# Hybrid decoder layer: the V projection woven into the QK projection, attention lookahead of three steps at chunk starts, and one bias add per step

## The chip, the cores and the metric

The kernel runs on the 8 cores of one Trainium2 chip. Each core computes one sequence of the batch of 8 by itself (no exchange between cores). The metric is device microseconds of the slowest core.

## What is computed

One layer over x (4096 tokens, width 1024 per core): RMS norm, an input projection into two head groups, and an output projection with the residual.

```python
h = rms_norm(x, norm_gain)
z = h @ w_in                                    # 1024 -> 6144
y_lru = rg_lru(conv4(z_lru)) * silu(g_lru)      # group A: recurrence, 8 blocks of 128
q, k = rms_norm(zq), rms_norm(zk)               # group B: 8 heads, 2 components of 64 each
p_c  = softmax(q_c @ k_c.T / 8 + bias)          # c = 1, 2; causal; T5 bias by distance
att  = (p_1 - lam * p_2) @ v                    # v: 128 wide
y_att = rms_norm(att) * 0.8 * silu(g_att)
out  = x + concat(y_lru, y_att) @ w_out
```

The T5 bias is constant beyond a distance of 128 tokens. The kernel takes that constant out of the softmax, so that only key blocks at or next to the diagonal get a bias add.

## The kernel before

The program is a list of operations, each with its engine, its reads and its writes. Each engine runs its own operations in the order in which they were written; waits on the other engines follow from reads and writes of named resources. One resource is one PSUM bank (`("ps", b)`, 8 banks of 512 fp32 columns). An operation that writes a bank waits until the last readers of that bank are done.

Stages, in order: norm and transpose of x into `xT`; the recurrence (lines 317 to 408; its gate matmuls are L370 and L375, which wait for the DVE copies of L366); then 8 heads; then the output projection (L671). All projections of 128 output rows go through `proj_fm` (L282), 8 matmuls of 512 columns into one bank.

A head runs as follows.

- **V stage** (heads 0 and 4 alone, for four heads each): 32 groups (one per 128 tokens) of 8 matmuls of 512 columns (L473), each copied by DVE into `Vc` (L476). Banks come from `nbank(4)`, 0 to 3 in turn.
- **QK stage**: 16 units, q then k, 8 chunks of 512 tokens each. `ip1` projects into bank b1 (L282) and ACT squares it (L488). `ip2` sums squares by one matmul with a block of ones (L495) into bank b2, ACT takes Ln (L497) and Exp (L499) for the inverse root, and DVE multiplies b1 with it into `qT` or `kT` (L502). The loop writes `ip1` of unit u, then `ip2` of unit u-1. Banks come from `nbank(8)`, all 8 in turn. b1 is held from `ip1` until the multiply of L502.
- **Gate stage**: 8 more projections, tanh (L516) and multiply (L518).
- **Attention**: 144 steps (qc, kb): query chunk qc of 512 queries against key block kb of 128 keys, kb from 0 to 4qc+3. `s_qk` writes the two score matmuls of a step (L534, L536: one component each, on 64 rows each) into one of two pairs of banks (0 and 1, or 2 and 3), DVE adds the bias on steps with kb >= 4qc-1 (L545, one add per component), and ACT takes the exponential of both components in one instruction into a buffer `pt` (L550, three buffers). `s_pv` multiplies a step's `pt` with `Vc` (L565, up to 8 matmuls of 129 columns) and accumulates in banks 4 to 6 over the whole chunk.
- **Chunk tail**: when a chunk's last `s_pv` is written, `tail1` follows: DVE copies banks 4 to 6 out (L576, three copies) and normalizes (L578 to L588). 8 steps later `tail2` follows (ACT L594, L596; DVE L599), 5 steps after that `tail3` (4 PE transposes L610, DVE L615, store).

The order of attention is a loop over i: `s_qk(i)`, then tails that are due, then `s_pv(i - 2)`. So the first `s_pv` of a chunk, which has to wait for the tail copies of the chunk before, stands on PE ahead of `s_qk` of that chunk's step kb = 3.

```python
for ui in range(len(units) + 1):
    if ui < len(units):
        ip1(*units[ui])
    if ui >= 1:
        ip2(*units[ui - 1])
```

Of the kernel before, what the change touches and what calls it, by code (L numbers as in the profile page):

```python
# [12 lines left out]
ALU = mybir.AluOpType  # L13
# [103 lines left out]
def build(stop=None, dbg=False):  # L117
# [49 lines left out]
    biasT = sb([128, 8, 256], F32)  # L167
# [120 lines left out]
    def nbank(n=8, lo=0):  # L288
        b = lo + bankc[0] % n
        bankc[0] += 1  # L290
        return b
# [139 lines left out]
    NB_IP = 8  # L431
    zsq = [sb([128, 512], BF16, at) for _ in range(NZ)]
    rq = [sb([128, 512], F32, at) for _ in range(NZ)]
    NPT = 3
    pt = [sb([128, 2, 512], BF16, at) for _ in range(NPT)]
    accs2 = [sb([128, 8 * 129], F32, at) for _ in range(2)]
    rden2 = [sb([128, 8], F32, at) for _ in range(2)]
# [22 lines left out]
    for h in range(8):  # L460
        if h + 1 < 8:
            load_wh(h + 1)
        w = wh[h % 2]
        wres = ("wh", h % 2)
        if h % 4 == 0:
            load_wv(h // 4)
            for tb in range(32):
                bk_ = nbank(4)

                def fv(e, tb=tb, bk_=bk_):  # L470
                    r = None
                    for k in range(8):
                        r = e.matmul(ps[:, bk_, :], xT[:, k, tb * 128:(tb + 1) * 128], wv[:, k, :], start=(k == 0), stop=(k == 7))  # L473
                    return r
                op("pe", fv, reads=["wv"] + [("xT", k, tb // 4) for k in range(8)], writes=[("ps", bk_)])
                op("dve", lambda e, tb=tb, bk_=bk_: e.tensor_copy(  # L476
                    out=Vc[:, tb, :, 0:128], in_=ps[:, bk_, :].rearrange("p (a b) -> p a b", a=4)),
                   reads=[("ps", bk_)], writes=["Vc"])
        units = [(which, tc) for which in (0, 1) for tc in range(8)]
        st = {}  # L480

# [24 lines left out]
        for ui in range(len(units) + 1):  # L506
            if ui < len(units):
                ip1(*units[ui])
            if ui >= 1:
                ip2(*units[ui - 1])  # L510
        for tc in range(8):
            i2 = zi[0] % NZ
            zi[0] += 1
            b1 = nbank(NB_IP)
            proj_fm(w, 2, tc, b1, wres)
            op("act", lambda e, i2=i2, b1=b1: e.activation(out=rq[i2][:], in_=ps[:, b1, :], func=AF.Tanh, scale=0.5),  # L516
               reads=[("ps", b1)], writes=[("rq", i2)])
            op("dve", lambda e, tc=tc, i2=i2, b1=b1: e.scalar_tensor_tensor(out=sgT[:, tc * 512:(tc + 1) * 512], in0=rq[i2][:], scalar=1.0,  # L518
                                                                           in1=ps[:, b1, :], op0=ALU.add, op1=ALU.mult),
               reads=[("ps", b1), ("rq", i2)], writes=[("sg", tc)])  # L520
# [5 lines left out]
        def s_qk(i, h=h):  # L526
            qc, kb = steps[i]
            j0 = max(0, kb - 4 * qc)
            c0 = j0 * 128
            sb_ = (i % 2) * 2  # L530
            sres = [("ps", sb_), ("ps", sb_ + 1)]

            def fqk(e):
                e.matmul(ps[:, sb_, c0:512], kT[0:64, kb * 128:(kb + 1) * 128], qT[0:64, qc * 512 + c0:(qc + 1) * 512],  # L534
                         start=True, stop=True)
                return e.matmul(ps[:, sb_ + 1, c0:512], kT[64:128, kb * 128:(kb + 1) * 128],  # L536
                                qT[64:128, qc * 512 + c0:(qc + 1) * 512], start=True, stop=True)
            op("pe", fqk, reads=[("qk", 0, qc), ("qk", 1, kb // 4)], writes=sres)
            if kb >= 4 * qc - 1:
                if kb == 4 * qc - 1:  # L540
                    cc0, wdt, bc0 = 0, 128, 128
                else:
                    cc0, wdt, bc0 = c0, min(256, 512 - c0), 0
                for comp in range(2):
                    op("dve", lambda e, comp=comp: e.tensor_tensor(  # L545
                        out=ps[:, sb_ + comp, cc0:cc0 + wdt], in0=ps[:, sb_ + comp, cc0:cc0 + wdt],
                        in1=biasT[:, h, bc0:bc0 + wdt], op=ALU.add),
                       reads=["biasT", ("ps", sb_ + comp)], writes=[("ps", sb_ + comp)])
            p_ = pt[i % NPT]
            op("act", lambda e: e.activation(out=p_[:, :, c0:512], in_=ps[:, sb_:sb_ + 2, c0:512], func=AF.Exp),  # L550
               reads=sres, writes=[("pt", i % NPT)])

# [67 lines left out]
            yidx += 1  # L620

        TD = 8
        LA = 2
        for i in range(nst + LA):
            if i < nst:
                s_qk(i)
            for dd in [d_ for d_ in deferred if d_[0] <= i]:
                dd[1]()
                deferred.remove(dd)
            if i >= LA:  # L630
                s_pv(i - LA)
                qc_, kb_ = steps[i - LA]
                if kb_ == 4 * qc_ + 3:
                    tail1(qc_, qc_ % 2)
                    deferred.append((i + TD, lambda qc_=qc_: tail2(qc_, qc_ % 2)))
                    deferred.append((i + TD + 5, lambda qc_=qc_: tail3(qc_, qc_ % 2)))
        for dd in deferred:
            dd[1]()
    sch.barrier()
# [150 lines left out]
```

How the kernel before makes its waits and increments, by code:

```python
    def emit(self, name, eng, sems):  # L99
        waited = {}
        for o in self.q[name]:
            for d in o.deps:
                if self._skip(o, d):
                    continue
                if waited.get(d.dom, 0) >= d.value:
                    continue
                eng.wait_ge(sems[d.dom], d.value)
                waited[d.dom] = d.value
            r = o.fn(eng)
            if isinstance(o.dom, tuple):
                for i in r:
                    i.then_inc(sems[o.dom], 16)
            elif o.signal:
                r.then_inc(sems[o.dom], 1)
```

## Time and profile before

| | |
|---|---|
| median of 2 runs | 2947.98 us (2877.15 and 3018.81) |
| the profiled execution | 2884.85 us, of which the span of the trace 2883.3 us |
| spans of the 8 cores in it | 2863.0 to 2883.3 us |
| PE matmul busy | 2235.2 us (78%) |
| ACT busy | 1729.1 us (60%) |
| DVE busy | 1346.2 us (47%) |
| granted TensorE clock, mean of the core | 0.884 of full speed |
| chain that ended last, by engine | PE 51%, ACT 18%, DVE 16%, issue 8%, DMA 5% |

The profile is of the slowest core, and the rows below are of that core. Times in the timeline count from the start of the span. PE is the matmul engine; its busy time is modelled and overlaps, so the spacing of starts says more than the duration of one matmul. A granted clock of 1.00 is 2.4 GHz and 0.50 is 1.2 GHz. Of the two runs one lies 4.9% above the other; the profiled execution is close to the lower one.

### The profile page before, as it was taken

How to read it: one execution, taken by the hardware profiler on the slowest of the kernel's cores; microseconds unless marked ns; L12 is line 12 of the kernel's file. 1: busy time of each engine (PE TensorE's matmuls, PEld its weight loads, DVE VectorE, ACT ScalarE, POOL GpSimd, SP SyncE). 2: the span in 40 equal slices, each digit the busy share in tenths (PEclk: the TensorE clock that was granted, in tenths of full speed). 3: DMA queues.
4: the chain of work that ended last, by engine and by line, in shares of the span. 5: the costliest groups of instructions: out<-in, count | busy, mean ns of one | idle time of the engine just before them, and what ended most of it. 6: DMA issues, size and time to landing. Idle time of an engine off the chain costs nothing.

```text
span 2883.3 us, 46698 instructions; the slowest of 8 cores (2863.0 to 2883.3 us)
## 1 busy us (share of the span) xinstructions
PE 2235.2 (78%) x15791; PEld 1203.2 (42%) x15890; DVE 1346.2 (47%) x3200; ACT 1729.1 (60%) x2244; POOL 40.0 (1%) x50
## 2 busy tenths in 40 slices
PE   3478877739787878778868897887877877882999
PEld 3333333314354445345445444544543543551444
DVE  4567777853443453454354435335434434531111
ACT  2277777740677678568658445875866876780000
POOL 0000000000000000000000000000000000000000
PEclk7697789979899889889989997997988998896999
DMA  4511111030100100100020001001000000005655
GB/s 139 136 19 26 26 30 29 19 47 6 12 11 5 14 9 7 14 9 5 5 32 7 5 1 18 7 5 16 9 5 3 9 7 1 9 7 119 234 205 204
DMA packets 91636, 105.61 MB, mean 37 GB/s; under 512 B 44771, under 2 KB 72716, under 8 KB 91404
## 3 DMA queue, kind: packets, MB, share of 16 engines
q1 hardware_dynamic: 40748, 68.53, 7.3%
q0 software_dynamic: 46048, 17.30, 5.3%
q10 hardware_dynamic: 4608, 16.78, 1.5%
q8 instruction: 133, 2.18, 0.3%
q14 instruction: 99, 0.81, 0.1%
HBM read 86.34 MB, written 33.57 MB: 42 GB/s over the span
## 4 chain that ended last, share of the span: by engine, by line
PE 51%; ACT 18%; DVE 16%; issue 8%; DMA 5%; DVEq 1%; ACTq 1%; POOL 0%; SPq 0%; POOLq 0%
PE ps L282 14%; ACT t L550 13%; PE ps L565 11%; PE ps L534 8%; PE ps L671 6%; PE ps L473 4%; DVE t L576 3%; DVE ps L545 3%; DVE t L364 2%; PE ps L610 2%; DMA t<-mixscr 1%; PE ps L360 1%; DMA t<-w_out 1%; DMA t<-x 1%; PE ps L267 1%
## 5 line engine op out<-in xcount | busy, mean ns | idle before, releaser
L550 ACT ACTIVATE t<-ps 128x1024 bf16<-128x1024 f32 (+3 forms) x1152 | 1030.1, 962 | 314.4 <-DVE ps L545 154.3
L565 PE MATMUL ps<-t,t 128*128 128x129 bf16 x8448 | 738.3, 233 | 101.5 <-DVE t L576 97.1
L565 PEld LDWEIGHTS ps<-t,t 128*128 128x128 bf16 x8448 | 530.3, 103 | 360.9 <-issue 350.0
L282 PE MATMUL ps<-t,t 128*128 128x512 bf16 x2500 | 614.8, 399 | 19.8 <-DMA t<-w_in 14.9
L534 PE MATMUL ps<-t,t 64*128 64x512 bf16 (+3 forms) x1152 | 444.7, 387 | 169.4 <-ACT t L550 165.1
L536 PE MATMUL ps<-t,t 64*128 64x512 bf16 (+3 forms) x1152 | 454.1, 395 | 0.0
L282 PEld LDWEIGHTS ps<-t,t 128*128 128x128 bf16 x2560 | 261.6, 102 | 349.4 <-issue 102.5
L545 DVE TENSOR_TENSOR ps<-ps,t 128x256 f32<-128x256 f32 (+1 forms) x624 | 203.0, 376 | 279.7 <-PE ps L536 279.1
L671 PE MATMUL ps<-t,t 128*128 128x512 bf16 x1003 | 222.9, 382 | 48.2 <-DMA t<-w_out 42.7
L534 PEld LDWEIGHTS ps<-t,t 64*128 64x128 bf16 x1152 | 107.4, 94 | 323.6 <-issue 249.1
L488 ACT ACTIVATE t<-ps 128x512 bf16<-128x512 f32 x128 | 76.4, 597 | 215.0 <-PE ps L282 199.6
L502 DVE SCALAR_TENSOR_TENSOR t<-ps,t,t 128x512 bf16<-128x512 f32 x128 | 96.1, 751 | 182.9 <-PE ps L282 165.3
L599 DVE TENSOR_SCALAR t<-t,t 128x128 f32<-128x128 f32 x256 | 73.3, 286 | 224.2 <-ACT t L596 203.0
L671 PEld LDWEIGHTS ps<-t,t 128*128 128x128 bf16 x1024 | 100.4, 98 | 170.6 <-issue 52.9
L675 DVE TENSOR_TENSOR t<-ps,t 128x512 f32<-128x512 f32 x64 | 44.3, 692 | 226.7 <-PE ps L671 226.7
L576 DVE COPY t<-ps 128x387 f32<-128x387 f32 (+1 forms) x192 | 99.0, 516 | 104.4 <-PE ps L565 91.1
L473 PE MATMUL ps<-t,t 128*128 128x512 bf16 x501 | 113.2, 386 | 44.1 <-DMA t<-w_in 43.3
L610 PE MATMUL ps<-t,t 128*128 128x128 f32 x256 | 50.7, 330 | 74.5 <-DVE t L599 74.5
L536 PEld LDWEIGHTS ps<-t,t 64*128 64x128 bf16 x1152 | 107.4, 94 | 0.0
L584 DVE SCALAR_TENSOR_TENSOR t<-t,t,t 128x128 f32<-128x128 f32 x256 | 90.0, 352 | 29.3 <-DVE t L582 2.3
L372 ACT ACT_TABLE_LOAD x32 | 41.1, 1283 | 96.6 <-PE ps L370 88.9
L360 PE MATMUL ps<-t,t 128*128 128x512 bf16 x251 | 68.2, 417 | 38.0 <-DVE t L350 18.4
(92 smaller groups left out, 1805.2 us busy)
## 6 DMA issues: line engine op xcount, KB each, us to landing
t<-x SPq DMA_DIRECT2D x8, 2048.0 KB, 9.9
t<-mixscr SPq DMA_DIRECT2D x8, 2048.0 KB, 12.9
t<-x SPq DMA_DIRECT2D x32, 512.0 KB, 5.7
out<-t ACTq DMA_DIRECT2D x32, 512.0 KB, 5.2
t<-w_in POOLq DMA_DIRECT2D x40, 256.0 KB, 5.8
mixscr<-t SPq DMA_DIRECT2D x32, 256.0 KB, 2.3
mixscr<-t SPq DMA_DIRECT2D x64, 128.0 KB, 1.9
t<-w_out POOLq DMA_DIRECT2D x2, 2048.0 KB, 31.7
```

Of the source, the lines that this page charges most:

```text
L282: r = e.matmul(ps[:, bank, :], wt[:, widx, k, :], xT[:, k, tc * 512:(tc + 1) * 512], start=(k == 0), stop=(k == 7))
L360: r = e.matmul(ps[:, b3, :], dgw[c % 2][:, j, :], B[nm][:, o_ + q * 512:o_ + (q + 1) * 512], start=(j == 0), stop=(j == 3))
L473: r = e.matmul(ps[:, bk_, :], xT[:, k, tb * 128:(tb + 1) * 128], wv[:, k, :], start=(k == 0), stop=(k == 7))
L502: op("dve", lambda e: e.scalar_tensor_tensor(out=dst[:, tc * 512:(tc + 1) * 512], in0=ps[:, b1, :], scalar=gsc, in1=rq[i2][:], op0=ALU.mul ...
L534: e.matmul(ps[:, sb_, c0:512], kT[0:64, kb * 128:(kb + 1) * 128], qT[0:64, qc * 512 + c0:(qc + 1) * 512], start=True, stop=True)
L536: return e.matmul(ps[:, sb_ + 1, c0:512], kT[64:128, kb * 128:(kb + 1) * 128], qT[64:128, qc * 512 + c0:(qc + 1) * 512], start=True, stop= ...
L545: op("dve", lambda e, comp=comp: e.tensor_tensor(out=ps[:, sb_ + comp, cc0:cc0 + wdt], in0=ps[:, sb_ + comp, cc0:cc0 + wdt], in1=biasT[:, ...
L550: op("act", lambda e: e.activation(out=p_[:, :, c0:512], in_=ps[:, sb_:sb_ + 2, c0:512], func=AF.Exp), reads=sres, writes=[("pt", i % NPT)])
L565: r = e.matmul(ps[:, bank, o0:o0 + 129], p_[:, comp, j * 128:(j + 1) * 128], Vc[:, kb, hv, 0:129], start=(kb == 0 and a % 3 == 0), stop=(k ...
L576: op("dve", lambda e, bnk=bnk, n=n: e.tensor_copy(out=accs[:, bnk * 387:bnk * 387 + n * 129], in_=ps[:, 4 + bnk, 0:n * 129]), reads=[("ps" ...
L610: r = e.transpose(ps[:, 7, j * 128:(j + 1) * 128], yn[:, j, :], ident)
L671: r = e.matmul(ps[:, bk_, :], m[:, ei, j * 128:(j + 1) * 128], wo[:, ei, half * 512:(half + 1) * 512], start=(ei == 0), stop=(ei == 15))
```

## The change

Three edits, all in the heads.

1. **V into QK.** In heads 0 and 4 the 32 V groups no longer run first. Two of them are written between `ip1` of unit u and `ip2` of unit u-1, for the first 16 turns of the loop. They take their banks from `nbank(8)`, as `ip1` and `ip2` do.
2. **Lookahead.** `s_pv` of the step kb = 0 of chunks 1 to 7 is written one step later than before (three steps behind `s_qk` instead of two); the next step's `s_pv` follows it at once. `pt` has four buffers instead of three.
3. **Bias add.** The two adds of a step become one, over both banks, with the bias read twice through a stride of 0.

```diff
-    NPT = 3
+    NPT = 4
...
+        vgroups = []
         if h % 4 == 0:
             load_wv(h // 4)
-            for tb in range(32):
-                bk_ = nbank(4)
+            def vgroup(tb):
+                bk_ = nbank(NB_IP)
...
+            vgroups = list(range(32))
...
         for ui in range(len(units) + 1):
             if ui < len(units):
                 ip1(*units[ui])
+            for _ in range(2):
+                if vgroups:
+                    vgroup(vgroups.pop(0))
             if ui >= 1:
                 ip2(*units[ui - 1])
+        while vgroups:
+            vgroup(vgroups.pop(0))
...
-                for comp in range(2):
-                    op("dve", lambda e, comp=comp: e.tensor_tensor(
-                        out=ps[:, sb_ + comp, cc0:cc0 + wdt], in0=ps[:, sb_ + comp, cc0:cc0 + wdt],
-                        in1=biasT[:, h, bc0:bc0 + wdt], op=ALU.add),
-                       reads=["biasT", ("ps", sb_ + comp)], writes=[("ps", sb_ + comp)])
+                bsrc = biasT[:, h, bc0:bc0 + wdt]
+                bb = bass.AP(bsrc.tensor, bsrc.offset, [list(bsrc.ap[0]), [0, 2], [1, wdt]])
+                op("dve", lambda e: e.tensor_tensor(
+                    out=ps[:, sb_:sb_ + 2, cc0:cc0 + wdt], in0=ps[:, sb_:sb_ + 2, cc0:cc0 + wdt], in1=bb, op=ALU.add),
+                   reads=["biasT"] + sres, writes=sres)
...
-        LA = 2
-        for i in range(nst + LA):
+        def la_of(s_):
+            qc_, kb_ = steps[s_]
+            return 3 if (kb_ == 0 and qc_ > 0) else 2
+        pvn = 0
+        i = 0
+        while pvn < nst:
             if i < nst:
                 s_qk(i)
...
-            if i >= LA:
-                s_pv(i - LA)
-                qc_, kb_ = steps[i - LA]
+            while pvn < nst and (pvn <= i - la_of(pvn) or i >= nst + 3):
+                s_pv(pvn)
+                qc_, kb_ = steps[pvn]
...
+                pvn += 1
+            i += 1
```

What this does to the order on PE is seen at two places. The first is head 0, from the end of the V stage into the QK stage, before (L473 is a V matmul, L282 `ip1`, L495 `ip2`; t_101 is `wv`, t_99 the head's weights, t_102 to t_105 the squares; "waits" names the engines or DMAs on whose semaphores the row waits, "x7" says that seven such rows stand together):

```order
L473 MATMUL ps<-t_101,t_43 128x512 [waits dve]
L473 MATMUL ps<-t_101,t_43 128x512 x7
L282 MATMUL ps<-t_43,t_99 128x512 [waits dve,d_wh0]
L282 MATMUL ps<-t_43,t_99 128x512 x7
L282 MATMUL ps<-t_43,t_99 128x512 [waits dve]
L282 MATMUL ps<-t_43,t_99 128x512 x7
L495 MATMUL ps<-t_102,t_46 128x512 [waits dve,act]
L282 MATMUL ps<-t_43,t_99 128x512 [waits dve]
L282 MATMUL ps<-t_43,t_99 128x512 x7
L495 MATMUL ps<-t_103,t_46 128x512 [waits act]
L282 MATMUL ps<-t_43,t_99 128x512 x8
```

The same place in the changed kernel, turns 1 to 4 of the loop (`ip2` is now L497, a V matmul L475):

```order
L497 MATMUL ps<-t_102,t_46 128x512 [waits act]
L282 MATMUL ps<-t_43,t_99 128x512 x8
L475 MATMUL ps<-t_101,t_43 128x512 [waits dve]
L475 MATMUL ps<-t_101,t_43 128x512 x15
L497 MATMUL ps<-t_103,t_46 128x512 [waits act]
L282 MATMUL ps<-t_43,t_99 128x512 [waits dve]
L282 MATMUL ps<-t_43,t_99 128x512 x7
L475 MATMUL ps<-t_101,t_43 128x512 x16
L497 MATMUL ps<-t_104,t_46 128x512 [waits act]
L282 MATMUL ps<-t_43,t_99 128x512 [waits dve]
```

A turn now takes four banks in a row (one for `ip1`, two for V, one for `ip2`), so the eight banks come round every two turns instead of every four. The wait on DVE right behind `ip2` is that of `ip1` of unit u+2 for the bank of `ip1` of unit u.

And the end of that loop in the changed kernel, where two `ip2` rows come together and the gate stage follows:

```order
L282 MATMUL ps<-t_43,t_99 128x512 [waits dve]
L282 MATMUL ps<-t_43,t_99 128x512 x7
L475 MATMUL ps<-t_101,t_43 128x512 x16
L497 MATMUL ps<-t_104,t_46 128x512 [waits act]
L497 MATMUL ps<-t_105,t_46 128x512 [waits dve,act]
L282 MATMUL ps<-t_43,t_99 128x512 x24
```

The last `ip2` (L497 with t_105) has got a wait on DVE of its own: its bank is the one that `ip1` of the unit before it still holds.

The second place is the start of query chunk 4 on PE, before (L534 and L536 are the scores of one step, L565 its product with V; the first row is the last product of chunk 3, t_110 to t_112 are the three `pt` buffers):

```order
L565 MATMUL ps<-t_95,t_110 128x129 x2
L534 MATMUL ps<-t_96,t_97 128x512 [waits act]
L536 MATMUL ps<-t_96,t_97 128x512
L565 MATMUL ps<-t_95,t_111 128x129 [waits dve]
L565 MATMUL ps<-t_95,t_111 128x129 x7
L534 MATMUL ps<-t_96,t_97 128x512 [waits act]
L536 MATMUL ps<-t_96,t_97 128x512
L565 MATMUL ps<-t_95,t_112 128x129 x8
```

And the same start in the changed kernel (four buffers, t_110 to t_113; L541 and L543 are the scores, L572 the product; the row that waits for the tail copies is again the one with "waits dve"):

```order
L572 MATMUL ps<-t_95,t_113 128x129 x2
L541 MATMUL ps<-t_96,t_97 128x512 [waits act]
L543 MATMUL ps<-t_96,t_97 128x512
L541 MATMUL ps<-t_96,t_97 128x512 [waits act]
L543 MATMUL ps<-t_96,t_97 128x512
L572 MATMUL ps<-t_95,t_110 128x129 [waits dve]
L572 MATMUL ps<-t_95,t_110 128x129 x7
L572 MATMUL ps<-t_95,t_111 128x129 x8
L541 MATMUL ps<-t_96,t_97 128x512 [waits act]
```

One pair of scores (step kb = 3) has moved from behind the first product to ahead of it, and two products now stand between it and the next pair.

## Rows read from the trace of the kernel before

**Rows 1.** The page: span, and TensorE (busy us, share, instructions).

```profile
span 2883.3 us, 46698 instructions; the slowest of 8 cores (2863.0 to 2883.3 us)
...
PE 2235.2 (78%) x15791; PEld 1203.2 (42%) x15890; DVE 1346.2 (47%) x3200; ACT 1729.1 (60%) x2244; POOL 40.0 (1%) x50
```

**Rows 2.** Stretches (span, busy PE PEld DVE ACT POOL, PEclk, DMA, GB/s): V stage.

```profile
653.50:711.00 57.50, 57.24 (x252) 25.64 (x258) 21.45 (x31) 0.00 (x0) 0.00 (x0) 0.96 0.00 1
```

**Rows 3.** Timeline (start us, us, engine, line): QK stage's end, head 0.

```profile
741.53 0.38 PE L495 MATMUL ps<-t,t 128*128 128x512 bf16 x1
...
742.56 0.38 PE L495 MATMUL ps<-t,t 128*128 128x512 bf16 x1 [0.65 <-ACT t L488]
...
743.53 0.58 ACT L497 ACTIVATE t<-ps 128x512 f32<-128x512 f32 x1
...
744.20 0.63 ACT L499 ACTIVATE t<-t 128x512 f32<-128x512 f32 x1
...
744.94 0.75 DVE L502 SCALAR_TENSOR_TENSOR t<-ps,t,t 128x512 bf16<-128x512 f32 x1 [0.46 <-ACT t L499]
```

**Rows 4.** Line L370, recurrence stage: what PE waited for (us, times).

```profile
  DVE t L366: 33.2, 15
```

**Rows 5.** Busy by stretch (PEclk: granted clock): recurrence stage, then one fall.

```profile
380.00:609.00 229.00, 166.49 (x675) 69.08 (x687) 181.66 (x233) 177.47 (x203) 3.50 (x4) 0.93 0.10 24
...
401.90:405.20 3.30, 1.06 (x6) 0.56 (x6) 2.85 (x5) 1.17 (x3) 0.00 (x0) 1.00 0.00 0
405.30:408.60 3.30, 3.27 (x8) 1.18 (x8) 3.19 (x2) 3.29 (x6) 0.00 (x0) 0.50 0.00 0
```

**Rows 6.** Waits (us in total, times, longest).

```profile
ACT t L550 <- DVE ps L545: 154.3, 193, 6.2
...
PE ps L565 <- DVE t L576: 97.1, 51, 5.6
...
PE ps L473 <- DMA t<-w_in: 43.3, 1, 43.3
```

**Rows 7.** Timeline: attention without bias, head 0, query chunk 3.

```profile
808.14 4.70 ACT L550 ACTIVATE t<-ps 128x1024 bf16<-128x1024 f32 x5 [0.50 <-PE ps L536]
...
810.28 0.39 PE L534 MATMUL ps<-t,t 64*128 64x512 bf16 x1
...
811.16 0.39 PE L534 MATMUL ps<-t,t 64*128 64x512 bf16 x1
```

**Rows 8.** Timeline: boundary of query chunks 6 and 7, head 0.

```profile
896.92 1.76 DVE L576 COPY t<-ps 128x387 f32<-128x387 f32 x3 [1.45 <-PE ps L565]
...
897.26 0.37 PE L534 MATMUL ps<-t,t 64*128 64x512 bf16 x1 [0.44 <-ACT t L550]
...
898.82 0.61 PE L565 MATMUL ps<-t,t 128*128 128x129 bf16 x8 [1.17 <-DVE t L576]
...
899.37 0.39 PE L536 MATMUL ps<-t,t 64*128 64x512 bf16 x1
...
899.91 2.85 ACT L550 ACTIVATE t<-ps 128x1024 bf16<-128x1024 f32 x3 [0.97 <-PE ps L536]
```

**Rows 9.** Timeline of PE at half clock, head 0, chunk 2.

```profile
785.81 0.60 PE L534 MATMUL ps<-t,t 64*128 64x512 bf16 x1
...
786.36 1.05 PE L565 MATMUL ps<-t,t 128*128 128x129 bf16 x8
```

**Rows 10.** Groups by shape: bias adds (xcount | busy us, mean ns).

```profile
L545 DVE TENSOR_TENSOR ps<-ps,t 128x256 f32<-128x256 f32 x384 | 145.6, 427 | 88.3 <-PE ps L536 87.8
...
L545 DVE TENSOR_TENSOR ps<-ps,t 128x128 f32<-128x128 f32 x240 | 59.6, 294 | 191.5 <-PE ps L536 191.3
```

**Rows 11.** Timeline: the two bias adds of one step, 256 columns each.

```profile
891.30 0.76 DVE L545 TENSOR_TENSOR ps<-ps,t 128x256 f32<-128x256 f32 x2 [0.42 <-PE ps L536]
```

**Rows 12.** Busy by stretch: chunks 4 to 7 of heads 0 and 7.

```profile
821.00:928.00 107.00, 93.58 (x1004) 58.72 (x1002) 42.80 (x144) 93.85 (x111) 0.00 (x0) 0.98 0.02 6
...
2489.00:2596.00 107.00, 94.89 (x995) 59.50 (x992) 40.71 (x140) 91.92 (x108) 0.00 (x0) 0.95 0.02 7
```

More of the change, by code:

```diff
@@ L464, in build, with fv @@
         wres = ("wh", h % 2)
+        vgroups = []
         if h % 4 == 0:
             load_wv(h // 4)
-            for tb in range(32):
-                bk_ = nbank(4)
-                def fv(e, tb=tb, bk_=bk_):
+            def vgroup(tb):
+                bk_ = nbank(NB_IP)
+                def fv(e):
                     r = None
@@ L475, in build @@
                 op("pe", fv, reads=["wv"] + [("xT", k, tb // 4) for k in range(8)], writes=[("ps", bk_)])
-                op("dve", lambda e, tb=tb, bk_=bk_: e.tensor_copy(
-                    out=Vc[:, tb, :, 0:128], in_=ps[:, bk_, :].rearrange("p (a b) -> p a b", a=4)),
+                op("dve", lambda e: e.tensor_copy(out=Vc[:, tb, :, 0:128], in_=ps[:, bk_, :].rearrange("p (a b) -> p a b", a=4)),
                    reads=[("ps", bk_)], writes=["Vc"])
+            vgroups = list(range(32))
         units = [(which, tc) for which in (0, 1) for tc in range(8)]
```

## The prediction

> **What bounds the kernel now.** I read the page first, for the span and the share of PE [rows 1], then the stretches, stage by stage, then the waits of PE and ACT, and last the timeline at the places that the change touches. The V stage is a pure PE stage: 57.50 us for 32 groups of 8 matmuls, 57.24 of them busy, ACT at 0.00 [rows 2]. So it costs 57.50 / 256 = 0.22 us a matmul, 1.8 us a group, and has nothing that could be hidden in it. In attention away from the diagonal ACT sets the pace: five exponentials in a row take 4.70 us and three take 2.85 [rows 7, 8], so one comes every (4.70 - 2.85) / 2 = 0.92 us, and PE's steps (one pair of scores, one product) start at 810.28 and 811.16, 0.88 us apart [rows 7]. The two are nearly equal, so PE has no slack with which to catch up. What is lost in attention are waits: ACT waits 154.3 us for the bias adds, and PE waits 97.1 us, 51 times, for the copies of the chunk tail [rows 6].
>
> **Edit 1, V into QK: a loss.** The PE work stays the same, and PE is what both stages run on; moving V brings nothing by itself. But the order rows show a new wait on DVE behind `ip2`. With four banks taken a turn, `ip1` of unit u+2 needs the bank of `ip1` of unit u, and that is held until the DVE multiply behind `ip2` of unit u, which stands directly ahead on PE. Nothing is between, so PE stands still for the whole chain: the sum of squares, Ln, Exp, multiply. Its length is read at the end of the QK stage, where nothing else is in the way. L495 takes 0.38 us. From a score matmul's end to ACT's start it is 899.91 - 899.37 - 0.39 = 0.15 us [rows 8]. From the start of Ln at 743.53 over Exp at 744.20 to the end of the multiply, 744.94 + 0.75, it is 2.16 us [rows 3]. From DVE's end to PE's start it is 898.82 - 896.92 - 1.76 = 0.14 us [rows 8]. Sum 0.38 + 0.15 + 2.16 + 0.14 = 2.83 us, and less the 0.22 us that L495 would take anyway, PE is idle for 2.61 us.
>
> How often: `ip1` of units 3 to 15, 13 times, and once the last `ip2`, whose new wait the order rows show. That is 14 for each of heads 0 and 4, 28 x 2.61 = 73.1 us. In turn 2 the first V group waits for the bank of unit 0, behind 8 matmuls of cover: 2.61 - 8 x 0.22 = 0.85, twice 1.7 us. Behind the waiting `ip1` stand the next square on ACT and the next V groups; they only move along. Against it: the QK stage ended with two L495 at 741.53 and 742.56, 1.03 - 0.22 = 0.8 us of wait that the new one contains, twice 1.6 us [rows 3]. And in head 0 the first unit (8 x 0.22 = 1.8 us) now runs while PE waits 43.3 us for the V weights [rows 6]. The load of head 0's weights is issued ahead of them on POOL, as before. In sum 73.1 + 1.7 - 1.6 - 1.8 = +71.4 us.
>
> Then the clock. The recurrence stage shows what such idle times do: PE waits 15 times, 33.2 us, for L366, 2.2 us each [rows 4], and behind one of them the granted clock is at half (1.2 GHz) for the next 3.3 us [rows 5]. Over that stage it is 0.93, so (1 - 0.93) / 0.5 = 14% of 229 us = 32 us at half clock. If PE is busy then, half of that is lost, 16 us or 1.1 us per wait. Mine are 28 waits of 2.61 us: 28 x 1.1 = +30 us. The bounds: 0 if the clock holds, and 28 x 3.3 / 2 = 46 us if it falls behind each. I take 30, because the recurrence stage is the nearest in kind (waits of the same length between dense bursts).
>
> **Edit 2, lookahead: a small gain.** At a boundary PE now issues the scores of kb = 3 before it waits for the copies. The wait itself stays (the copies end when they did), and behind it two products run before the next scores. So of 7 boundaries a head, each can only gain the pair of scores that now lies inside the wait. Warm: the product at 898.82 is followed by scores at 899.37, 0.55 us; of a step of 0.88 us, 0.88 - 0.55 = 0.33 us are the scores [rows 7, 8]. At half clock scores start at 785.81 and the product at 786.36, 0.55 us [rows 9]. Chunks 4 to 7 gain 0.33 us, chunk 2 0.55 us. I put chunks 1 and 3 at nothing, from the order of the program: in chunk 1 the step kb = 3 has a bias add that stands behind the whole tail on DVE, and at chunk 3 the transposes of `tail3` are due and already fill the wait. 4 x 0.33 + 0.55 = 1.9 us a head, -15 us. Bounds: nothing, and the whole wait of 97.1 us (rival 2). The fourth buffer costs no time; without it the exponential of kb = 3 would wait for a product that is ready anyway.
>
> Chunks 4 to 7 also run partly at half clock: 0.95 to 0.98 granted in the eight stretches of 107 us and less, of which the first and last stand here [rows 12]. About 5% of 850 us is 43 us at half clock, where a step takes about 1.5 us (0.55 for the scores, then eight products that take 1.05 with some overlap [rows 9]) in place of 0.92, so some 17 us are lost. A fuller boundary may spare some of it: 0 to 17, I take -8.
>
> **Edit 3, one bias add: a small gain.** 624 adds become 312. Alone, 256 columns take 427 ns and 128 take 294 [rows 10], so 133 ns per 128 columns and 161 ns fixed; one add of 512 columns would take 427 + 267 = 694 ns. But the two adds of a step overlap now: the pair takes 0.76 us [rows 11]. The gain is 0.07 us a step, not 0.16. Of a chunk's five bias steps three lie in one chain (scores, add and exponential of every second step, since there are two pairs of score banks): 3 x 0.07 = 0.21 us, for 64 chunks -13 us. Bounds: nothing if the merged add takes 0.76, 312 x 0.07 = 22 us if each counts.
>
> The Trainium skill weighs this otherwise: "VectorE: DVE Perf Modes", section "The TRN2 errata", has each instruction pay a fixed part between instructions (151 cycles at 0.96 GHz in its formula for such an add, 0.157 us). By that, merging would be worth an estimated 312 x 0.157 = 49 us in place of 13. The fixed part agrees with the 161 ns of [rows 10]; that all of it shows between two adds is contradicted by the 0.76 us of [rows 11].
>
> **Sum.** The profiled execution took 2884.85 us, 1.55 more than its span [rows 1]; the median of the two runs shown is 2947.98, because one of them was slower by 4.9%, and I predict against the profiled one. 2884.85 + 71.4 + 30 - 15 - 8 - 13 = 2950 us, 2.3% slower. My case's own range is 2930 to 2970.
>
> **Rivals.** (1) The clock holds in the new waits: 2950 - 30 = 2920 us, 1.2% slower. For it: 32 us at half clock are fewer than 15 falls of 3.3 us, so not every wait there is followed by one [rows 4, 5]. Against it: the 2.2 us waits there are shorter than mine. The Trainium skill, "TensorE: Matmul & The Clock Gate", section "Why this matters for your kernels", speaks for it: the idle gap that it warns of is longer than 2.61 us. The half clock behind the wait in [rows 5] contradicts that.
> (2) The other side: the boundary wait vanishes wholly, because the step moved ahead of it lets ACT run on and PE then catches up. That gives back 97.1 us in place of 15 [rows 6]: 2950 - 82 = 2868 us, 0.6% faster. It decides from the point where over 90 of the 97 us come back. Against it: 0.88 us a step against 0.92 leaves PE nothing to catch up with [rows 7].
> (3) The stalls don't show, because the bank is free in time: 2950 - 71 - 30 = 2849 us, 1.2% faster. The order rows with their wait on DVE stand against it.
> (4) The clock falls behind every new wait: 2950 + 16 = 2966 us, 2.8% slower.
> (5) The merged add saves a whole fixed part on each step, 312 x 0.161 = 50 us in place of 13: 2950 - 37 = 2913 us, 1.0% slower.
>
> **Chances.** My case 0.55, (1) 0.14, (2) 0.09, (3) 0.04, (4) 0.12, (5) 0.06. A measurement of this kernel tells about 2% (58 us) from no change; the line is at 2942.5 us. Of my case, 2930 to 2970, two thirds lie above it: 0.37, and with (4) 0.49. Rivals (1), (2) and (5), most of (3) and the rest of mine lie within 2%: 0.47. Faster by over 2%, below 2827 us, would need (3) with larger gains: 0.04. The range leaves out (2) and (3) and takes in (1), (4) and (5), with some 15 us around them for the sizes of edits 2 and 3: 2900 to 2985 us.
>
> **What would show it.** In the changed profile: a wait of PE's projection (L282) for the multiply (now L504) of about 2.6 us, some 26 times, and one of L497 for it twice; the V and QK stages of head 0, from the first V matmul at 653.50 to the end of the last L495 at 742.78 now 89.3 us [rows 2, 3], at 125 to 140 us; a granted clock there clearly below the V stage's 0.96. At boundaries the exponential of kb = 3 follows that of kb = 2 without a gap, and the next gap comes one step later; the wait of L572 for the copies stays. Bias adds: 312 of about 0.69 us. I am wrong if L282 waits for something shorter, if the clock stays near full in those two stages, or if the exponentials of a boundary close up altogether.

## The result, and the profile after

The changed kernel takes 2938.62 us (median of 11 runs) where the kernel before, on the same chips, takes 2886.1: a ratio of 1.0179 [1.0152, 1.0206], slower by 52 us. That is clear of no change, and its interval reaches across 2%. The time lies in the predicted range, 11 us below the predicted 2950. The profiled execution took 2933.09 us. Single executions of every kernel here, one of these 11 among them (3162.07 us), come out some per cent slower whatever the kernel, and the ratios leave them out.

The page after (span, TensorE), to be read beside [rows 1]:

```profile
span 2931.2 us, 46262 instructions; the slowest of 8 cores (2907.5 to 2931.2 us)
...
PE 2248.3 (77%) x15890; PEld 1196.7 (41%) x15890; DVE 1324.9 (45%) x2888; ACT 1727.6 (59%) x2244; POOL 40.0 (1%) x50
```

The waits after (us in total, times, longest), which answer to [rows 6]:

```profile
PE ps L541 <- ACT t L557: 190.5, 299, 4.9
...
ACT t L557 <- DVE ps L553: 147.5, 182, 5.9
...
PE ps L282 <- DVE t L504: 64.0, 26, 2.8
...
PE ps L572 <- DVE t L583: 50.6, 48, 5.0
...
PE ps L497 <- DVE t L504: 5.0, 2, 2.5
```

Two things are plain. The new wait is there: 26 times 2.46 us for `ip1` and twice 2.5 us for the last `ip2`. And the wait for the tail copies, which the prediction had staying, has fallen from 97.1 us to 50.6.

One of the new waits, head 0 (timeline: start us, us, engine, line; in brackets the idle time ahead and who ended it):

```profile
699.97 0.38 PE L497 MATMUL ps<-t,t 128*128 128x512 bf16 x1
...
700.45 0.60 ACT L499 ACTIVATE t<-ps 128x512 f32<-128x512 f32 x1 [3.07 <-PE ps L497]
701.13 0.63 ACT L501 ACTIVATE t<-t 128x512 f32<-128x512 f32 x1
701.87 0.75 DVE L504 SCALAR_TENSOR_TENSOR t<-ps,t,t 128x512 bf16<-128x512 f32 x1 [0.94 <-ACT t L501]
...
702.76 2.87 PE L282 MATMUL ps<-t,t 128*128 128x512 bf16 x8 [2.41 <-DVE t L504]
```

From the start of `ip2` to the next `ip1` it is 2.79 us, 2.57 more than the 0.22 that `ip2` takes in a dense row (predicted 2.61). And the eight matmuls behind it take 2.87 us; in the dense V stage a group took 1.8 [rows 2]. That is the clock. Its level is in the stretches (span, busy PE, PEld, DVE, ACT, POOL, granted clock, DMA share, GB/s): first head 0 from the first V matmul to the end of the last `ip2`, then the whole stage ahead of head 4's attention.

```profile
656.50:795.40 138.90, 103.65 (x393) 41.57 (x394) 33.40 (x47) 27.35 (x45) 0.00 (x0) 0.88 0.00 0
...
1650.10:1817.30 167.20, 120.52 (x474) 49.31 (x474) 47.91 (x84) 35.54 (x59) 1.92 (x3) 0.88 0.01 1
```

The same two stretches in the kernel before:

```profile
653.50:742.80 89.30, 88.22 (x393) 39.56 (x402) 32.65 (x46) 25.47 (x45) 0.00 (x0) 0.98 0.00 1
...
1617.70:1732.90 115.20, 102.59 (x464) 46.65 (x474) 47.74 (x85) 33.83 (x61) 1.74 (x3) 0.96 0.01 2
```

So the V and QK part of head 0 grew from 89.3 us to 138.9, and head 4's whole stage from 115.2 to 167.2, at 0.88 of full clock instead of 0.98 and 0.96.

The boundary of chunks 6 and 7 after, which answers to [rows 8] (timeline, head 0):

```profile
945.65 3.77 ACT L557 ACTIVATE t<-ps 128x1024 bf16<-128x1024 f32 x4 [0.41 <-PE ps L543]
...
946.48 1.76 DVE L583 COPY t<-ps 128x387 f32<-128x387 f32 x3 [1.85 <-PE ps L572]
...
947.73 0.37 PE L541 MATMUL ps<-t,t 64*128 64x512 bf16 x1 [0.52 <-ACT t L557]
...
948.38 1.07 PE L572 MATMUL ps<-t,t 128*128 128x129 bf16 x16 [0.26 <-DVE t L583]
...
949.38 0.39 PE L541 MATMUL ps<-t,t 64*128 64x512 bf16 x1
...
949.92 1.94 ACT L557 ACTIVATE t<-ps 128x1024 bf16<-128x1024 f32 x2 [0.50 <-PE ps L543]
```

Now four exponentials follow one another, kb = 0 to 3, the scores of kb = 3 (947.73) lie inside the wait for the copies, and behind the copies two products run as one row of 16 matmuls in 1.00 us before the next scores.

The bias adds by shape after (xcount | busy us, mean ns), which answer to [rows 10]:

```profile
L553 DVE TENSOR_TENSOR ps<-ps,t 128x512 f32<-128x512 f32 x192 | 133.1, 698 | 94.0 <-PE ps L543 94.0
...
L553 DVE TENSOR_TENSOR ps<-ps,t 128x256 f32<-128x256 f32 x120 | 51.7, 431 | 190.4 <-PE ps L543 190.0 <-issue 0.2
```

Where the time went, for all kernels of this study. "Attention" is the sum over the eight heads from the first exponential's start to the last one's end; "half" is the time of it at half clock by the records of the granted clock; "stage 4" is the stretch between the attention of heads 3 and 4. All are medians over the eight cores of the profiled execution, in us, worked out from the trace.

| kernel | ratio to before | attention | half | stage 4 |
|---|---|---|---|---|
| before | 1 | 1362.8 | 304 | 115.2 |
| after | 1.0179 [1.0152, 1.0206] | 1309.9 | 227 | 167.7 |
| edit 1 alone | 1.0336 [1.0266, 1.0405] | 1364.0 | 300 | 166.6 |
| edit 2 alone | 0.9898 [0.9811, 0.9986] | 1321.4 | 246 | 115.3 |
| edit 3 alone | 0.9957 [0.9914, 1.0000] | 1348.4 | 277 | 115.7 |
| edits 2 and 3 | 0.9834 [0.9765, 0.9904] | 1308.7 | 225 | 115.8 |
| after, waits of edit 1 filled | 1.0082 [1.0053, 1.0111] | 1309.1 | 220 | 152.5 |
| after, V behind `ip2` (times of the second measurement) | 0.9813 [0.9785, 0.9842], again 0.9758 [0.9658, 0.9857] | 1308.6 | 219 | 114.9 |
| after, three `pt` buffers (computes something else, see below) | 1.0540 [1.0519, 1.0561] | 1411.4 | 309 | 167.7 |
| edits 2 and 3, four steps | 0.9880 [0.9848, 0.9911] | 1312.9 | 241 | 116.2 |
| before, boundary wait of chunks 4 to 7 filled | 0.9943 [0.9898, 0.9987] | 1342.2 | 263 | 116.2 |
| V behind `ip2`, four steps early | 0.9756 [0.9727, 0.9786] | 1297.7 | 208 | 114.6 |
| the same, five steps in chunk 2 | 0.9780 [0.9699, 0.9860] | 1295.2 | 222 | 114.6 |

Kernels with the same attention agree closely here: 1362.8 and 1364.0 us without edits 2 and 3, 1308.6 to 1309.9 in the four with both and three steps. So a difference of a few microseconds in attention can be read from the traces where the ratio cannot tell it.

The start of head 0's attention moved from 751.7 to 801.1 us, +49.4; stage 4 grew by 52.5; attention fell by 52.9; what comes after attention by 2.8. Sum +46.2, and the medians of the spans differ by 46.5. So the change is one loss of 102 us and a gain of 53, and the question is what each is made of.

### The profile page after: what moved, and what is told of

It reads as the page before. It is cut to its first block, busy times and chain, and to the rows that moved or that the text cites. A ratio compares the mean times of both kernels' runs of the same rounds, so it can differ in the third digit from the quotient of the medians.

```text
span 2931.2 us, 46262 instructions; the slowest of 8 cores (2907.5 to 2931.2 us)
## 1 busy us (share of the span) xinstructions
PE 2248.3 (77%) x15890; PEld 1196.7 (41%) x15890; DVE 1324.9 (45%) x2888; ACT 1727.6 (59%) x2244; POOL 40.0 (1%) x50
## 4 chain that ended last, share of the span: by engine, by line
PE 50%; ACT 18%; DVE 18%; issue 8%; DMA 4%; DVEq 1%; ACTq 0%; POOL 0%; SPq 0%; POOLq 0%
PE ps L282 14%; ACT t L557 13%; PE ps L572 11%; PE ps L684 8%; PE ps L541 7%; PE ps L475 4%; DVE t L583 3%; DVE ps L553 2%; DVE t L364 2%; PE ps L617 2%; PE ps L360 1%; DMA t<-w_out 1%; DMA t<-x 1%; DMA t<-w_in 1%; DVE t L400 1%
## 5 line engine op out<-in xcount | busy, mean ns | idle before, releaser
L572 PE MATMUL ps<-t,t 128*128 128x129 bf16 x8448 | 712.2, 230 | 54.1 <-DVE t L583 50.6
L282 PE MATMUL ps<-t,t 128*128 128x512 bf16 x2560 | 643.0, 409 | 110.1 <-DVE t L504 64.0
L572 PEld LDWEIGHTS ps<-t,t 128*128 128x128 bf16 x8448 | 519.0, 102 | 291.6 <-issue 281.0
L541 PE MATMUL ps<-t,t 64*128 64x512 bf16 (+3 forms) x1152 | 436.1, 380 | 194.2 <-ACT t L557 190.5
L282 PEld LDWEIGHTS ps<-t,t 128*128 128x128 bf16 x2560 | 263.3, 104 | 460.6 <-issue 227.7
L543 PE MATMUL ps<-t,t 64*128 64x512 bf16 (+3 forms) x1152 | 446.0, 388 | 0.0
L553 DVE TENSOR_TENSOR ps<-ps,t 128x512 f32<-128x512 f32 (+1 forms) x312 | 182.6, 595 | 284.4 <-PE ps L543 284.0
L684 PE MATMUL ps<-t,t 128*128 128x512 bf16 x1024 | 222.9, 381 | 40.3 <-DMA t<-w_out 40.3
L541 PEld LDWEIGHTS ps<-t,t 64*128 64x128 bf16 x1152 | 107.0, 93 | 353.1 <-issue 278.7
L504 DVE SCALAR_TENSOR_TENSOR t<-ps,t,t 128x512 bf16<-128x512 f32 x128 | 96.1, 751 | 171.4 <-PE ps L282 126.1
L684 PEld LDWEIGHTS ps<-t,t 128*128 128x128 bf16 x1024 | 100.5, 98 | 162.7 <-issue 43.4
L499 ACT ACTIVATE t<-ps 128x512 f32<-128x512 f32 x128 | 75.9, 593 | 110.7 <-PE ps L497 110.7
L475 PE MATMUL ps<-t,t 128*128 128x512 bf16 x512 | 131.2, 415 | 10.4 <-DMA t<-w_in 9.0
L478 DVE CAST t<-ps 128x512 bf16<-128x512 f32 x64 | 44.3, 692 | 203.8 <-PE ps L475 203.8
L617 PE MATMUL ps<-t,t 128*128 128x128 f32 x256 | 50.5, 330 | 75.8 <-DVE t L606 75.8
L543 PEld LDWEIGHTS ps<-t,t 64*128 64x128 bf16 x1152 | 107.1, 93 | 0.0
```

The source lines that it names most:

```text
L282: r = e.matmul(ps[:, bank, :], wt[:, widx, k, :], xT[:, k, tc * 512:(tc + 1) * 512], start=(k == 0), stop=(k == 7))
L504: op("dve", lambda e: e.scalar_tensor_tensor(out=dst[:, tc * 512:(tc + 1) * 512], in0=ps[:, b1, :], scalar=gsc, in1=rq[i2][:], op0=ALU.mul ...
L553: op("dve", lambda e: e.tensor_tensor(out=ps[:, sb_:sb_ + 2, cc0:cc0 + wdt], in0=ps[:, sb_:sb_ + 2, cc0:cc0 + wdt], in1=bb, op=ALU.add), r ...
L572: r = e.matmul(ps[:, bank, o0:o0 + 129], p_[:, comp, j * 128:(j + 1) * 128], Vc[:, kb, hv, 0:129], start=(kb == 0 and a % 3 == 0), stop=(k ...
L617: r = e.transpose(ps[:, 7, j * 128:(j + 1) * 128], yn[:, j, :], ident)
L684: r = e.matmul(ps[:, bk_, :], m[:, ei, j * 128:(j + 1) * 128], wo[:, ei, half * 512:(half + 1) * 512], start=(ei == 0), stop=(ei == 15))
```

## The experiments

**Each edit alone.** Edit 1 alone is the kernel before without the loop of the V stage, its groups kept in `vgroups` as in the change, and with

```diff
...
             if ui < len(units):
                 ip1(*units[ui])
+            for _ in range(2):
+                if vgroups:
+                    vgroup(vgroups.pop(0))
             if ui >= 1:
                 ip2(*units[ui - 1])
...
```

> Edit 1 alone on the kernel before. My theory (PE stalls 28 times for the DVE multiply of the unit before, and the clock falls in the stalls): + 71 for the stalls and + 30 for the clock, so about 100 us above the kernel before, ratio 1.035, with PE waiting for L502's successor about 26 times 2.5 us. Rival (the stalls are small and the rest of the loss comes from edits 2 and 3): ratio under 1.02.

Measured: 1.0336, +97 us of 2885. Its waits on PE and its stage ahead of head 4's attention are those of the changed kernel:

```profile
PE ps L282 <- DVE t L504: 63.4, 26, 2.8
...
PE ps L497 <- DVE t L504: 5.0, 2, 2.5
```

Attention stays where it was (1364.0 against 1362.8). The whole loss is edit 1's.

Edit 2 alone is the kernel before with `NPT = 4`, `la_of` as in the change, and

```diff
...
-            if i >= LA:
-                s_pv(i - LA)
+            while pvn < nst and (pvn <= i - la_of(pvn) or i >= nst + 3):
+                s_pv(pvn)
...
```

> Edit 2 alone (lookahead at chunk starts, four pt buffers). The two traces give attention 52 us less in all. Theory A (the bias add gives its 13 us, the lookahead the rest, a part of it through the clock): 35 to 40 us below the kernel before, ratio 0.987. Theory B, as predicted (15 us from the scores, 8 from the clock): 23 us, ratio 0.992. The half-clock time of attention tells how much is the clock: as before (about 300 us) if the clock has no part.

Measured: 0.9898, -29 us with an interval of -54 to -4. The trace is sharper: attention is 41.4 us shorter, and the other stages are as before. The forecast was 23. Chunk 3 stands out, because the forecast put it at nothing: it takes 148.7 us over the eight heads where it took 160.9. Its start in head 0 before the change (timeline):

```profile
802.29 1.11 PE L610 MATMUL ps<-t,t 128*128 128x128 f32 x4
...
803.37 1.03 PE L565 MATMUL ps<-t,t 128*128 128x129 bf16 x8
...
804.33 0.60 PE L534 MATMUL ps<-t,t 64*128 64x512 bf16 x1
...
805.10 1.02 ACT L550 ACTIVATE t<-ps 128x1024 bf16<-128x1024 f32 x1 [1.56 <-PE ps L536]
```

and with edit 2 alone:

```profile
800.89 1.12 PE L610 MATMUL ps<-t,t 128*128 128x128 f32 x4
...
801.94 0.61 PE L534 MATMUL ps<-t,t 64*128 64x512 bf16 x1
...
802.48 1.92 PE L565 MATMUL ps<-t,t 128*128 128x129 bf16 x16
...
802.98 1.02 ACT L550 ACTIVATE t<-ps 128x1024 bf16<-128x1024 f32 x1 [0.85 <-PE ps L536]
```

The transposes do fill the wait, as the prediction said. But the product behind them ran at half clock, 0.96 us ahead of the scores that ACT was waiting for. With the scores in front, the exponential starts 2.09 us after the transposes instead of 2.81.

Edit 3 alone is the kernel before with

```diff
-                for comp in range(2):
-                    op("dve", lambda e, comp=comp: e.tensor_tensor(
...
+                op("dve", lambda e: e.tensor_tensor(
+                    out=ps[:, sb_:sb_ + 2, cc0:cc0 + wdt], in0=ps[:, sb_:sb_ + 2, cc0:cc0 + wdt], in1=bb, op=ALU.add),
...
```

> Edit 3 alone (one bias add per step). Theory A and the prediction: 13 us below the kernel before, ratio 0.9955. Rival (each merged add saves the whole fixed part of an instruction, 312 times 0.16): 50 us below, ratio 0.983. Second rival (the merged add takes as long as the pair): no change.

Measured: 0.9957 [0.9914, 1.0000], -12 us, an interval that just reaches no change; in the trace attention is 14.4 us shorter. From the exponential of the step two ahead of the diagonal's first to that of the chunk's last step, the median over heads and cores falls from 6.05 to 5.86 us in chunk 5 and as much in chunks 6 and 7: 0.19 us a chunk where 0.21 was forecast. Over all chunks that stretch gives about 10 us. The merged add takes 698 and 431 ns here as well.

Edits 2 and 3 together, without edit 1:

> Edits 2 and 3 without edit 1. If the edits add up: the kernel before less 52 us, 2834 us, ratio 0.982, with V and QK stages as before. If edit 1 had a hidden gain in attention (through banks or the clock), less than that: ratio over 0.985.

Measured: 0.9834, -48 us, attention 54.1 us shorter, where 41.4 and 14.4 make 55.8: the edits add up.

**The loss of edit 1: bank or clock?** If the stalls come from the order of the banks, then the same V groups behind `ip2` have to cost nothing, because they then stand between `ip2` and the `ip1` that wants the bank. The changed kernel with

```diff
+            if ui >= 1:
+                ip2(*units[ui - 1])
             for _ in range(2):
                 if vgroups:
                     vgroup(vgroups.pop(0))
-            if ui >= 1:
-                ip2(*units[ui - 1])
```

> The changed kernel with one line moved: the two V groups of a turn are written behind ip2 of the unit before instead of ahead of it. Banks, work and buffers stay. My theory (the stall is the bank of ip1, and two V groups of 3.5 us cover the 2.6 us of the chain): the stalls and the clock falls vanish, about 100 us less than the changed kernel, 2835 us, ratio to the kernel before 0.982. Rival (interleaving V costs by itself, through DVE copies or bank turnover): over 2880 us.

Measured: 0.9813 [0.9785, 0.9842]. The same kernel once more:

> The same kernel as the one with the V groups behind ip2. It points to a version ahead of both kernels: ratio to the kernel before 0.98 again, V and QK stage of head 4 as in the kernel before (115 us between the heads' exponentials), no wait of L282 for the multiply, about 10 us at half clock there.

Measured: 0.9758 [0.9658, 0.9857]. No wait of L282 for L504 is left in its trace, and the stage ahead of head 4's attention is back at the length of before, at 0.96 (stretch):

```profile
1590.50:1704.90 114.40, 102.94 (x474) 46.66 (x474) 46.52 (x84) 33.91 (x59) 1.93 (x3) 0.96 0.01 2
```

The loss goes away whole, from +102 us to nothing that can be told: head 0's attention starts at 746.8 us where it started at 751.7, but it starts at 748.3 with edit 3 alone, which does nothing there. So the loss hangs on what stands between `ip2` and the next `ip1`, not on the weaving nor on eight banks as such.

To part the clock from the stalls, the waits were kept and PE was given other work in them: 11 matmuls of 512 columns behind `ip2` (11 x 0.22 = 2.4 us), whose result nobody reads. The changed kernel with

```diff
...
             if ui >= 1:
                 ip2(*units[ui - 1])
+                if h % 4 == 0 and 2 <= ui <= 15:
+                    fb = (bankc[0] + 1) % NB_IP
...
+                        for k in range(11):
...
+                    op("pe", ffill, reads=["wv"], writes=[("ps", fb)])
...
```

> The changed kernel with 11 extra matmuls (2.4 us, into a bank that is free and overwritten later, result unused) behind ip2 of units 1 to 14 in heads 0 and 4, that is, inside the stall. The stall stays as long as it is, but PE is busy in it. My theory (30 us of the loss is the clock that falls in the stalls): 2938 less 30, about 2908 us, with the granted clock near full in the V and QK stages. Rival 1 (the clock has no part in it): 2938 us or above. The stall of 2.6 us stays visible as busy time in both.

Measured: 1.0082, 28 us less than the changed kernel. Stage 4 (stretch):

```profile
1625.20:1777.20 152.00, 137.56 (x615) 60.67 (x628) 47.90 (x84) 35.55 (x59) 1.91 (x3) 0.97 0.01 2
```

The waits kept their length: from the start of `ip2` to the next `ip1` it is 2.79 us at most units in this trace too. The clock is back at 0.97, and the stage is 15.2 us shorter (152.5 against 167.7, medians); head 0's is 15.5 shorter. What is left over the kernel before, 152.5 - 115.2 = 37.3 us, is the 14 stalls. In the changed kernel stage 4 holds 41.0 us at half clock, before and here 10.2, so 30.8 us more at half clock cost 15.2 us. The loss of a V head is 37 us of standing still and 15 us of clock, as predicted (36.5 and 15).

**The gain of edit 2: more of it, and what it is made of.** Is the clock part real? Five matmuls that nobody reads, written ahead of the product of kb = 0 in chunks 4 to 7 of the kernel before, move nothing else:

```diff
             if i >= LA:
+                if steps[i - LA][1] == 0 and steps[i - LA][0] >= 4:
...
+                        for k in range(5):
...
+                    op("pe", ffill, writes=[("ps", 7)])
                 s_pv(i - LA)
```

> The kernel before with 5 extra matmuls of 512 columns (1.1 us, into bank 7, result unused) ahead of the first product of chunks 4 to 7, that is, inside the boundary wait; no scores are moved. The trace of before has about 49 us at half clock in chunks 4 to 7 of the eight heads, that of the lookahead alone 19. Theory A (much of the lookahead's gain is the clock that stays up because PE is busy in the wait): the half-clock time of those chunks falls to 25 us or less and their time by 8 to 15 us, ratio 0.996. Theory B (the gain is the scores alone, the clock follows from other things): half-clock time and time of those chunks as before, ratio 1.000.

Measured: 0.9943 [0.9898, 0.9987], and over chunks 4 to 7 the clock is full in all eight heads. The first head's stretch and the sum of the eight:

```profile
843.70:950.70 107.00, 97.64 (x1028) 60.01 (x1026) 42.77 (x144) 94.84 (x113) 0.00 (x0) 1.00 0.02 7
...
sum 855.30, PE 781.00 PEld 480.11 DVE 341.10 ACT 758.53 POOL 0.00; mean PE 97.62 PEld 60.01 DVE 42.64 ACT 94.82 POOL 0.00
```

The same sum of the kernel before:

```profile
sum 871.60, PE 760.28 PEld 475.77 DVE 341.20 ACT 761.05 POOL 0.00; mean PE 95.03 PEld 59.47 DVE 42.65 ACT 95.13 POOL 0.00
```

and of the changed kernel:

```profile
sum 840.00, PE 747.34 PEld 470.94 DVE 330.57 ACT 757.30 POOL 0.00; mean PE 93.42 PEld 58.87 DVE 41.32 ACT 94.66 POOL 0.00
```

More work on PE, and 16 us less time on these cores. By the medians over the cores, 49.5 us at half clock are gone and chunks 4 to 7 are 17.6 us shorter (the sum of the chunks below). A microsecond at half clock costs 17.6 / 49.5 = 0.36 us here, less than the 15.2 / 30.8 = 0.49 of stage 4, where PE alone sets the pace.

By chunk, over eight heads (us in all; us at half clock; medians over the cores, from the trace):

| chunk | 1 | 2 | 3 | 4 | 5 | 6 | 7 |
|---|---|---|---|---|---|---|---|
| before | 115.2; 90 | 179.8; 76 | 160.9; 64 | 172.4; 5 | 203.2; 10 | 235.3; 20 | 261.2; 10 |
| edit 2 alone | 115.0; 85 | 178.4; 80 | 148.7; 38 | 174.1; 19 | 195.2; 0 | 224.8; 0 | 252.3; 0 |
| boundary wait filled | 116.1; 105 | 176.3; 68 | 162.9; 70 | 170.5; 0 | 199.1; 0 | 227.7; 0 | 257.2; 0 |

Chunk 4 goes the other way, and the clock says why. From its first exponential to its sixth a head without half clock there takes 5.78 us before (head 7 6.06). With edit 2, alone or in the changed kernel, such a head takes 5.1 to 5.3, and one with 3.1 to 3.4 us at half clock takes 6.4 to 6.8. Of the 64 starts of chunk 4 (8 heads on 8 cores) 12 had half clock before, 40 with edit 2 alone and 38 in the changed kernel. The order gains 0.5 us at this boundary too, and the clock takes it back. Why it falls there more often has not been found out.

**Would one step more take the rest of the wait?** Edits 2 and 3, five buffers, and the products of kb = 0 and 1 written later:

```diff
-            return 3 if (kb_ == 0 and qc_ > 0) else 2
+            return 4 if (kb_ == 0 and qc_ > 0) else 3 if (kb_ == 1 and qc_ > 0) else 2
```

> Edits 2 and 3 without edit 1, with the lookahead at a chunk's start made one step longer still (four steps for kb = 0, three for kb = 1, five pt buffers): the scores of kb = 4 also stand ahead of the wait. If each pair of scores inside the wait saves its 0.33 us: 10 to 15 us less than edits 2 and 3 alone. Rival (the wait ends before PE gets there, or the scores of kb = 4 wait for the exponential of kb = 2, so nothing is left): the same within 5 us.

Measured: 0.9880 [0.9848, 0.9911], against 0.9834 [0.9765, 0.9904] with three steps: the expected gain is not there, and the two ratios are not told apart. The traces say where it went. PE's waits:

```profile
PE ps L534 <- ACT t L550: 227.8, 349, 5.1
...
PE ps L565 <- DVE t L576: 13.7, 8, 1.7
```

With three steps they are:

```profile
PE ps L534 <- ACT t L550: 188.0, 293, 5.0
...
PE ps L565 <- DVE t L576: 50.5, 49, 4.7
```

The wait for the copies is all but gone, 50.5 to 13.7 us, and the wait for the exponentials has grown by 39.8. The scores of kb = 4 need a pair of banks that ACT still reads, and behind them three products come in a row. Chunks 2 and 3 gain 15.9 us by it (322.2 to 306.3), chunks 4 to 7 lose 19.9 (837.9 to 857.8), and their half clock goes from 12 to 51 us; at the 0.36 us of above these 39 us make an estimated 14 of the 19.9. A wait that has vanished from the list is no gain by itself.

So the four steps belong where they pay. V behind `ip2`, edits 2 and 3, five buffers, and

```diff
-            return 3 if (kb_ == 0 and qc_ > 0) else 2
+            return max(2, {2: 4, 3: 4}.get(qc_, 3 if qc_ > 0 else 2) - kb_)
```

> V groups behind ip2, one bias add, and the lookahead of four steps at the start of chunks 2 and 3 alone (three at the others, five pt buffers). The trace with four steps at every chunk gave chunks 0 to 3 about 17 us less and chunks 4 to 7 about 18 us more than three steps. Theory (the early chunks' waits are long enough for one more pair of scores, the later ones' are not): 10 to 17 us below the kernel with the V groups behind ip2, so about 2820 us, ratio to the kernel before 0.975, with chunks 4 to 7 at 840 us. Rival (the gain in the early chunks was chance of the clock): the same as with three steps, ratio 0.981.

Measured: 0.9756 [0.9727, 0.9786], 2810.10 us, faster than both kernels. Attention is 1297.7 us, 10.9 less than with three steps everywhere: chunk 2 from 174.6 to 169.2, chunk 3 from 148.3 to 143.0. And five steps in chunk 2 (six buffers), in place of the last line above:

```diff
+            return max(2, {2: 5, 3: 4}.get(qc_, 3 if qc_ > 0 else 2) - kb_)
```

> As the one above, with five steps at the start of chunk 2 (six pt buffers). The wait there was 5.6 us in the kernel before, the longest of all, so a further pair of scores also lies inside it. Theory: its exponential of kb = 4 also runs inside the wait, 4 to 8 us less in all. Rival: the products that pile up behind the wait at half clock (1 us each) take it back: the same within 4 us.

Measured: 0.9780 [0.9699, 0.9860], not told apart from the former. In the trace chunk 2 takes 166.9 us and attention 1295.2, 2.5 less where 4 to 8 were expected: the rival's "the same within 4 us" fits.

**The fourth buffer.** The prediction said that it costs nothing, and that without it an exponential would wait for a product that is ready anyway. The changed kernel with

```diff
-    NPT = 4
+    NPT = 3
```

> The changed kernel with three pt buffers instead of four. My theory (the exponential of kb = 3 would then wait for the first product of the chunk, which waits for the tail copies): the gain of the lookahead goes, 25 to 40 us above the changed kernel. Rival (the scores ahead of the wait alone are what counts, since PE is the bound behind it): within 8 us of the changed kernel.

Measured: 1.0540, by the ratios 104 us slower than with four, where 25 to 40 were expected. The expectation had the cause wrong too. This kernel computes something else: the exponential of kb = 3 is written ahead of the product of kb = 0, takes its buffer, and the product reads kb = 3 in its place. So the product waits for that exponential. The waits of PE:

```profile
PE ps L572 <- ACT t L557: 112.6, 59, 7.3
...
PE ps L572 <- DVE t L583: 38.7, 8, 5.1
```

The wait on the copies has become a longer one on ACT. So the fourth buffer is not a matter of time; the order of edit 2 needs it. What three buffers would cost with an order that stays right was not tried.

## Why the prediction held, and where it did not

**Edit 1** held in every term. The list of waits shows the 26 and 2 that the order gave; one measures 2.46 us on average and 2.57 in the row shown (predicted 2.61); the partial wait of turn 2 shows as 1.4 us on the V matmuls (1.7). Sum of the waits 64.0 + 5.0 + 1.4 = 70.4 us against 73.1 + 1.7. Head 4's stage grew by 52.5 us and head 0's by 49.4, where 36.5 + 0.85 - 0.8 + 15 = 51.6 and 1.8 less were forecast. Alone it costs 97 us, and in the changed kernel 102; 101 were predicted. Rival (3), no stalls, fell with the list of waits.

**The clock** behind the waits was the term with the widest bounds, 0 to 46 us; 30 was taken, and the filled waits gave back 28 in the whole and 15 for each V head. So rivals (1) and (4) fall: the clock neither holds nor falls behind every wait. That 30 came so close is in part luck. The 1.1 us a wait came from putting all 32 us at half clock of the recurrence stage to its 15 waits for L366. In the same stretch PE also waited 15 times, 25.9 us in all, ahead of L360; spread over all 30 waits the same row gives 16 / 30 = 0.53 us a wait, and 15 us in place of 30.

The Trainium skill, "TensorE: Matmul & The Clock Gate", section "Why this matters for your kernels", warns of idle gaps that are longer than these 2.57 us. Here the shorter ones were enough: the granted clock is 0.88 in this stretch and 0.97 when the gaps are filled.

**Edit 2** is the step that failed in size: -15 and -8 us were put down, and with it alone attention is 41.4 us shorter. Three parts of it:

- *The scores in chunks 4 to 7*: 0.33 us a boundary was predicted. At the boundary shown (chunks 6 and 7) the exponential of kb = 2 starts at 947.47 (945.65 and two steps) and that of kb = 4 at 949.92, 2.45 us apart; before, by the median over the heads and cores at chunk 7, 2.00 + 0.92: a gain of 0.47. I had counted two products at 0.55 us each, but back to back they take 1.00, and the step that is saved is ACT's 0.92, not PE's 0.88. Over 32 boundaries that is an estimated 15 us instead of 11.
- *Chunks 1 to 3*: chunk 1, put at nothing, gained 0.2; chunk 2, put at 4.4 us, gained 1.4; chunk 3, put at nothing, gained 12.2. The argument on chunk 3 asked only whether the wait was filled, not in what order the work behind it came.
- *The clock*: half clock in attention fell from 304 to 246 us. At 0.36 us each that is 21 us, where 8 were taken out of 0 to 17; the bound counted chunks 4 to 7 alone (there from 49.5 to 19), and chunk 3 gave most of the rest (64 to 38). The price itself was right: 17 us for 43 is 0.39.

15 + 1.4 + 21 = 37 of the 41 us; the rest is not accounted for, and the 0.36 is measured in chunks 4 to 7 and only carried to the others. The sign held. The prediction also said that the wait for the copies stays, and half of it went away. Rival (2) wanted over 90 of its 97 us back: it falls, with 46 us less waiting and 41 us less time. That four steps let nearly the whole wait go away without a further gain shows that its 97 us were never the prize.

**Edit 3** held: 698 and 431 ns (predicted 694 and 427), 0.19 us a chunk (0.21), 12 to 14 us in all (13). Rival (5), 50 us, falls. Of the 14 us, about 10 lie in the diagonal's chain; that the others are clock (half clock 304 to 277) is argued only.

The Trainium skill, "VectorE: DVE Perf Modes", section "The TRN2 errata", has a fixed part paid between instructions, by which 49 us were estimated. The fixed part is in the trace: 698 and 431 ns differ by 267 for 256 columns, which leaves 164 ns. But two adds that follow each other do not pay it twice in full: the pair took 0.76 us where twice 427 ns would be 0.85 [rows 10, 11], and 12 to 14 us were gained, not 49.

**The fourth buffer**: the sentence on it was wrong, as shown above. No number hung on it.

**The sum.** The forecast was +65 us on 2884.85; the change gave +52 by the ratio, and +46.5 by the medians of the spans. Edit 1 and edit 3 are right within 2 us by the trace, and edit 2 gained 18 us more than forecast, about the 19 that the spans lack. With those 18 the forecast would have been 2932 us, on the other side of the line at 2942.5, where the measured 2938.62 also lies.

## What to carry to other kernels

Count what an operation holds while another engine works on it, and how many turns the rotation of buffers gives it: two V groups in a turn halved the turns, and the same groups one place later in the order cost nothing. Work woven into a loop belongs between an engine's last step of a chain and its first that waits for the end of that chain. A lookahead is sized for each place by what it does to the time there, not by the wait that it removes: four steps gained 16 us in two chunks and cost 20 in four others, while nearly all of the wait went away.

## What the runs showed of the hardware

Waits of 2 to 2.6 us between dense rows of matmuls lowered the granted clock here, though not each of them did. One of 2.2 us stands ahead of the fall in [rows 5]; 14 of 2.5 us in stage 4 raised its time at half clock from 10.2 to 41.0 us, and the same waits with matmuls in them left it at 10.2. Like places do not all fare alike: in the changed kernel 38 of 64 starts of chunk 4 fell to half clock, for 3.1 to 3.4 us, and the other 26 did not.

Matmuls whose result nobody reads, placed in the boundary wait, brought the clock to 1.00 over chunks 4 to 7 and made the kernel of before faster by 0.6% [0.1, 1.0] with nothing else changed. A microsecond at half clock cost 0.49 us in stage 4, where PE alone works (15.2 us for 30.8), and 0.36 us in chunks 4 to 7, where ACT sets the pace (17.6 us for 49.5).
